# Cores 4 to 7 run one common program: the shared tile's rows reordered per core, with rotary rows and mask tables as data

### Which function is being tuned?

```python
def _masked_softmax(s, q_pos, k_pos):
    mask = (k_pos[None, :] // CHUNK) <= (q_pos[:, None] // CHUNK)
    return jax.nn.softmax(jnp.where(mask, s, -jnp.inf), axis=-1)
...
h = _rmsnorm(x, norm_a[l])
q, k, v, g = jnp.split(h @ w_in_a[l], [A_QK, 2 * A_QK, 2 * A_QK + A_WIDTH], axis=-1)
q = _rope(q.reshape(b, s, 2 * A_HEADS, A_HEAD_DIM), pos)
k = _rope(k.reshape(b, s, 2 * A_HEADS, A_HEAD_DIM), pos)
...
a = p[:, :, 0] - lam * p[:, :, 1]
return jnp.einsum('bhqk,bkhe->bqhe', a.astype(v.dtype), v)
```

### Which lines change?

There are five bodies in place of eight: cores 4 to 7 run one body, in which each treats its quarter as rows 0 to 31 of tile 7. The launch gives each core its role's number. For cores 4 to 7 the host puts the core's own rows ahead of the others in tile 7 of `x`, `xT` and the rotary table, the rest of the same 64-row chunk behind them. The mask tables of tile 7 become data: its score mask spans all 128 keys of the tile in place of the last 64, and 128 more columns of the column table are loaded.

```diff
-OWN = [[SAMPLE, 0], [1, 2, 3], [4, 5], [6], [7], [7], [7], [7]]
+ROLES = [[SAMPLE, 0], [1, 2, 3], [4, 5], [6], [7]]
+ROLE_OF = [0, 1, 2, 3, 4, 4, 4, 4]
+OWN = [ROLES[r] for r in ROLE_OF]
...
+def block_mask(pe, consts, out, bank, n, whole, rows):
+
+    if whole:
+        pe.matmul(out[:, bank, n - P:n], rows, consts["mask_k"][:, 64:64 + P], start=False, stop=False)
+    else:
+        pe.matmul(out[:, bank, n - 64:n], rows, consts["mask_k"][:, 0:64], start=False, stop=False)
...
-        MASK_K = 64 + (9 * P if role.sample else 0)
+        MASK_K = 64 + (9 * P if role.sample else P if role.shared else 0)
...
-                        pe.matmul(sc[:, bank, n - 64:n], consts["mask_q"][:, 0:P], consts["mask_k"][:, 0:64],
-                                  start=False, stop=False)
+                        whole = t == role.shared
+                        block_mask(pe, consts, sc, bank, n, whole, consts["mask_q"][:, P:2 * P] if whole else consts["mask_q"][:, 0:P])
...
-                        first, count = (p * P + role.row0, R) if ch else (p * P, P)
+                        first, count = p * P, R if ch else P
...
-    def branch(core):
-        if core == 0:
+    def branch(role):
+        if role == 0:
             build(nc, dram, Role(0))
             return
-        with nc.If(number == core):
-            build(nc, dram, Role(core))
+        with nc.If(number == role):
+            build(nc, dram, Role(role))
         with nc.Else():
-            branch(core - 1)
-
-    branch(CORES - 1)
+            branch(role - 1)
+
+    branch(len(ROLES) - 1)
...
+def own_rows_first(arrays, core):
...
+    order = sorted(range(P), key=lambda n: (n // rows != mine // rows, n // 64 != mine // 64, n))
...
+    mq[0, P:2 * P][chunk == 0] = 1.0
+    mk[0, 64:64 + P][chunk == 1] = -1e30
+    cs = arrays["cs"].reshape(P, TILES, 96).copy()
+    cs[:, tile, :] = cs[order, tile, :]
...
+    maps = [{**{f"in_{k}": a for k, a in own_rows_first(arrays, core).items()}, "in_core": np.full((1, 1), ROLE_OF[core], np.int32)}
+            for core in range(CORES)]
```

More of the change, by code:

```diff
@@ L46, with __init__ @@
 class Role:
-    def __init__(self, core):
-        self.core = core
-        self.own = OWN[core]
+    def __init__(self, number):
+        self.number = number
+        self.own = ROLES[number]
         self.tiles = self.own if SAMPLE in self.own else list(range(max(self.own) + 1))
-        sharing = [c for c in range(CORES) if OWN[c] == self.own]
-        self.copies = len(sharing)
+        self.copies = ROLE_OF.count(number)
         self.rows = P // self.copies
-        self.row0 = sharing.index(core) * self.rows
+        self.shared = max(self.own) if self.copies > 1 else None
         self.own_at = [self.tiles.index(t) for t in self.own]
@@ L64, in named @@
     def named(self, name):
-        return f"core{self.core}_{name}"
+        return f"core{self.number}_{name}"
     def place(self, slot):
@@ L648, in _ @@
             dve.wait_ge(masks_loaded, 32)
+            own_mask = P if role.shared else 0
             dve.tensor_copy(consts["mask_q"][:, 0:2 * P], masks[:, 0:2 * P])
             dve.tensor_copy(consts["mask_q"][:, 2 * P:3 * P].rearrange("p (c n) -> p c n", c=role.copies),
-                            masks[:, role.row0:role.row0 + role.rows].unsqueeze(1).to_broadcast([P, role.copies, role.rows]))
+                            masks[:, own_mask:own_mask + role.rows].unsqueeze(1).to_broadcast([P, role.copies, role.rows]))
             dve.tensor_copy(consts["mask_k"][:, 0:MASK_K], masks[:, 2 * P:]).then_inc(masks_ready, 1)
@@ L1245, in _ @@
             for j, t in enumerate(role.own):
-                sp.dma_start(cs[0:R, j, :], dram["cs"][role.row0:role.row0 + R, t * 96:(t + 1) * 96]).then_inc(cs_loaded, 16)
+                sp.dma_start(cs[0:R, j, :], dram["cs"][0:R, t * 96:(t + 1) * 96]).then_inc(cs_loaded, 16)
             for k in range(2):
@@ L1510, in scores @@
                     elif k0 + n == (t + 1) * P:
-                        pe.matmul(sc[:, bank, n - 64:n], consts["mask_q"][:, 2 * P:3 * P], consts["mask_k"][:, 0:64],
-                                  start=False, stop=False)
+                        block_mask(pe, consts, sc, bank, n, t == role.shared, consts["mask_q"][:, 2 * P:3 * P])
                     q = qrT[:, j, h, :].rearrange("p h n -> p (h n)")
@@ L1658, in own_x1 @@
         def own_x1(t):
-            return dram["x1"][t * P + role.row0:t * P + role.row0 + role.rows, :]
+            return dram["x1"][t * P:t * P + role.rows, :]
         gate = far(ctx, "gate_b", [P, OWNED, D], F32) if OWNED > 1 else None
@@ L1723, in build_all @@
 def build_all(nc, dram):
-    number = nc.values_load(dram["core"], min_val=0, max_val=CORES - 1, skip_runtime_bounds_check_because="the launch gives each core its number")
-    def branch(core):
-        if core == 0:
+    number = nc.values_load(dram["core"], min_val=0, max_val=len(ROLES) - 1, skip_runtime_bounds_check_because="the launch gives each core the number of its role")
+    def branch(role):
+        if role == 0:
             build(nc, dram, Role(0))
             return
-        with nc.If(number == core):
-            build(nc, dram, Role(core))
+        with nc.If(number == role):
+            build(nc, dram, Role(role))
         with nc.Else():
-            branch(core - 1)
-    branch(CORES - 1)
+            branch(role - 1)
+    branch(len(ROLES) - 1)
 def tables():
@@ L1761, in tables @@
             "small": np.tile(np.array([[-0.5, EPS]], f), (P, 1)), "cs": np.ascontiguousarray(cs)}
+def own_rows_first(arrays, core):
+    import numpy as np
+    copies = ROLE_OF.count(ROLE_OF[core])
+    if copies == 1:
+        return arrays
+    tile, rows = max(OWN[core]), P // copies
+    mine = (core - ROLE_OF.index(ROLE_OF[core])) * rows
+    order = sorted(range(P), key=lambda n: (n // rows != mine // rows, n // 64 != mine // 64, n))
+    tokens = np.arange(TOK)
+    tokens[tile * P:(tile + 1) * P] = tile * P + np.array(order)
+    chunk = np.array(order) // 64
+    mq, mk = arrays["mask_q"].copy(), arrays["mask_k"].copy()
+    mq[:, P:2 * P], mk[:, 64:64 + P] = 0.0, 0.0
+    mq[0, P:2 * P][chunk == 0] = 1.0
+    mk[0, 64:64 + P][chunk == 1] = -1e30
+    cs = arrays["cs"].reshape(P, TILES, 96).copy()
+    cs[:, tile, :] = cs[order, tile, :]
+    return {**arrays, "x": arrays["x"][tokens], "xT": np.ascontiguousarray(arrays["xT"][:, tokens]), "mask_q": mq, "mask_k": mk,
+            "cs": cs.reshape(P, TILES * 96)}
 def kernel(x_prompt, x_sample, cache_k_a, cache_v_a, cache_ckv, cache_kpe, norm_a, w_in_a, lam_a, subln_a, w_out_a,
@@ L1814 @@
     build_all(nc, dram)
-    maps = [{**{f"in_{k}": a for k, a in arrays.items()}, "in_core": np.full((1, 1), core, np.int32)} for core in range(CORES)]
+    maps = [{**{f"in_{k}": a for k, a in own_rows_first(arrays, core).items()}, "in_core": np.full((1, 1), ROLE_OF[core], np.int32)}
+            for core in range(CORES)]
     results = run(nc, maps, core_ids=list(range(CORES))).results
```

### What does the profiler show before the change?

One profiled execution on the slowest core, in us unless ns is written; L12 is line 12 of the kernel. 1 busy time (PEld: TensorE's weight loads), 2 busy tenths in 40 slices (PEclk: granted clock), 3 DMA queues, 4 the chain that ended last, 5 costly groups with the idle time before them and its releaser, 6 DMA issues. The chain is left out here.

```text
span 869.1 us, 12785 instructions; the slowest of 8 cores (734.7 to 869.1 us)
## 1 busy us (share of the span) xinstructions
PE 778.1 (90%) x4132; PEld 631.6 (73%) x4132; DVE 490.0 (56%) x1121; ACT 454.0 (52%) x1299; POOL 257.0 (30%) x530
## 2 busy tenths in 40 slices
PE   0589999999999999999999999996599997897775
PEld 0367888888888888888888888885488886875562
DVE  0467766766675765675665666565243433356614
ACT  0477656565665565665665666565233332346523
POOL 0055434434434434433434444342100000220000
PEclk9989999999999999999999999998699998798898
DMA  0964111111111111111111111110543230745401
GB/s 15 258 214 143 37 46 31 46 38 46 31 40 43 46 38 37 40 52 32 46 35 37 42 47 37 42 36 13 157 124 112 59 101 26 236 131 162 170 0 40
DMA packets 55381, 62.75 MB, mean 72 GB/s; under 512 B 7216, under 2 KB 39728, under 8 KB 55280
## 3 DMA queue, kind: packets, MB, share of 16 engines
q1 hardware_dynamic: 55280, 61.58, 23.7%
HBM read 55.50 MB, written 6.06 MB: 71 GB/s over the span
## 5 line engine op out<-in xcount | busy, mean ns | idle before, releaser
L102 PE MATMUL core_a_pj<-core_wide_h,core_a_xTh 128*128 128x512 f32 x512 | 215.6, 421 | 29.1 <-DVE core_wide_l L535 29.1
L103 PE MATMUL core_a_pj<-core_wide_l,core_a_xTh 128*128 128x512 f32 x512 | 204.2, 399 | 0.0
L104 PE MATMUL core_a_pj<-core_wide_h,core_a_xTl 128*128 128x512 f32 x512 | 204.1, 399 | 0.0
L102 PEld LDWEIGHTS core_a_pj<-core_wide_h,core_a_xTh 128*128 128x128 f32 x512 | 97.6, 191 | 47.5 <-issue 29.0
L470 ACT ACTIVATE core_a_p<-core_a_sc,core_a_nmax 128x256 f32<-128x256 f32 (+7 forms) x128 | 94.1, 739 | 56.4 <-DVE core_a_nmax L576 55.7
L104 PEld LDWEIGHTS core_a_pj<-core_wide_h,core_a_xTl 128*128 128x128 f32 x512 | 97.4, 190 | 24.2
L103 PEld LDWEIGHTS core_a_pj<-core_wide_l,core_a_xTh 128*128 128x128 f32 x512 | 97.8, 191 | 17.8
L456 ACT ACTIVATE core_a_aT<-core_a_tr 128x512 f32<-128x512 f32 (+2 forms) x96 | 47.1, 491 | 120.0 <-PE core_a_tr L362 120.0
L576 DVE TENSOR_REDUCE core_a_nmax<-core_a_sc 128x1 f32<-128x256 f32 (+7 forms) x128 | 93.5, 752 | 9.6 <-PE core_a_sc L346 8.3
L676 POOL TENSOR_TENSOR core_a_roped<-core_a_xcos,core_a_xsin 128x128 f32<-128x128 f32 x128 | 83.0, 667 | 45.3 <-DVE core_a_xsin L623 45.3
L346 PE MATMUL core_a_sc<-core_a_km,core_a_ql 128*128 128x384 f32 (+4 forms) x192 | 76.3, 398 | 0.0
(11 more groups left out here) (190 smaller groups left out, 1436.9 us busy)
## 6 DMA issues: line engine op xcount, KB each, us to landing
core_a_raw<-in_w_in_a SPq DMA_DIRECT2D x64, 256.0 KB, 2.8
core_p_raw<-in_w_b SPq DMA_DIRECT2D x24, 192.0 KB, 3.3
core_a_xraw<-in_xT SPq DMA_DIRECT2D x8, 512.0 KB, 5.8
core_oin<-in_x SPq DMA_DIRECT2D x8, 512.0 KB, 6.5
scratch_o<-core_a_og SPq DMA_DIRECT2D x64, 64.0 KB, 1.5
core_oin<-scratch_o SPq DMA_DIRECT2D x8, 512.0 KB, 5.1
core_oa_x<-in_x SPq DMA_DIRECT2D x8, 512.0 KB, 3.9
core_w_out_b<-in_w_out_b SPq DMA_DIRECT2D x2, 2048.0 KB, 14.8
```

The lines of the kernel that those rows point to most:

```text
L102: pe.matmul(out, stat[0], mov[0], start=first, stop=False)
L103: pe.matmul(out, stat[0], mov[1], start=False, stop=False)
L104: return pe.matmul(out, stat[1], mov[0], start=False, stop=last)
```

### How long did it take before?

| | |
|---|---|
| time, median of 3 runs | 869.56 us (868.77 to 873.27) |
| span of the profiled execution (core 4, the slowest) | 869.1 us |
| spans of cores 0 to 7 | 734.7, 745.1, 861.3, 834.5, 869.1, 861.4, 855.8, 850.7 us |
| start of the first matmul on cores 0 to 7 | 53.71, 47.72, 38.52, 33.88, 29.07, 23.36, 17.69, 10.40 us |
| PE busy on core 4 | 778.1 us (90%) |
| VectorE / ScalarE busy on core 4 | 490.0 us (56%) / 454.0 us (52%) |
| granted TensorE clock, cores 4 to 7 | 0.963 to 0.966 |

### What was expected?

Core 4's late start was taken to set the time. Core 7's start of 10.4 us plus 840.3 behind it gave 850.7; with small allowances for mask and colliding loads, 851.5 us was forecast, 847.5 to 857 in 8 of 10 cases.

### Did it help?

The kernel after takes 862.06 us (median; 860.85 to 864.11), the ratio to before is 0.99 (95% interval 0.9871 to 0.9929). It became faster by about 1%, where some 2% were forecast. The profiled execution spans 861.0 us, against 869.1 before. Executions in which the cores of one die show a lower granted clock and run some per cent longer (here one of the kernel before, at 920.35 us) are left out of the ratios.

The account below looks back on a forecast made before the run.

Parts of the forecast that it names:

- The start: First matmul on cores 4 to 7: passing over no body, all begin at core 7's 10.4 us; core 4 began at 29.07.
- Core 2: Next longest core: passes over two bodies in place of five, so 861.3 - 38.52 + 23.36 = 846.1 us, not setting the time.
- The mask and the tables: Tile 7's sixteen mask matmuls twice as wide: at most 3.2 us, rather below 1; wider table off the path, reordered rows free.
- The cost of loading in step: First loads and weight loads behind layer 0 may collide when four cores load in step: 0 to 5 us allowed.
- the 840 us behind the first matmul: Span less start, alike on cores 7 and 4 (840.3 and 840.0 us); 840.3 was added to the new start.
- The warning that the prediction gave: Lockstep stretches loads or lowers the clock on all four cores by more than 18 us, ending near 875; slower: 0.02.

### Where the prediction was right, and where it failed

**The start: right.** The prediction held that a core begins later the more bodies it passes over in the nest of branches, and that cores 4 to 7 would all begin like core 7 before, at 10.4 us. They begin at 11.1 to 12.6 us, and core 4, which had begun at 29.07, gains 17.6 us there. Core 2 was reckoned at 846.1 us from its new place in the nest and measured 846.8. The Trainium skill, in "Runtime: NRT & Kernel Launch", section "Instruction fetch mechanics", says that a taken branch whose target lies outside the instruction window stops the engine for a fetch; the ladder of the starts before (10.40, 17.69, 23.36, 29.07 us on cores 7 to 4) agrees, though no run here shows the fetch itself.

**The mask and the tables: right.** Less than 1 us was expected of the wider mask, and it costs 0.4 us (sixteen matmuls of 230 ns in place of 203). With a body per core put back and all else of the change kept, the kernel took 870.67 us, a ratio of 0.9986 (0.9959 to 1.0013) to before, and the four cores needed 840.1 us on average behind their first matmul, against 839.1 before. The new body is slower by some 1 us at most.

**The cost of loading in step: mis-sized, and this is the step that failed.** The prediction took the 840 us behind the first matmul for a property of the work and added up 10.4 + 840.3 = 850.7 us. For loads that collide it allowed 0 to 5 us, and its number, 851.5 (847.5 to 857), lies only 0.8 us above that sum; the kernel took 862.06. Measured, the four cores start 1.3 us later on average than core 7 did (11.7 against 10.4), and they need 6.0 us more behind that than the 840.3 of the sum. (Their own average before was 839.1, so 7.2 us more than that.) The time is that of the slowest core, and in the profiled execution this one lies another 3.0 us above the mean of the four, 858.0 us; in the other three executions it was 1.0 to 4.7 us. So 850.7 + 1.3 + 6.0 + 3.0 = 861.0 us. The warning that the prediction gave, a lockstep that stretches the loads by more than the 18 us that the start gives back, had the right mechanism at somewhat over half of that size: the span ended 10.3 us above the sum.

**The main cause is that neighbouring cores, 4 with 5 and 6 with 7, load at the same moment.** With the changed program and cores 5 and 7 set to other work, cores 4 and 6, still in step with each other, took 850.0 and 849.3 us. With core 7 alone set to other work, core 6 took 851.0 us, and cores 4 and 5, beside it on the same die and in step with it, took 860.5 and 857.1. So neither the die as a whole nor the clock of the die costs the time, and it is not the body. Between core 4 and core 6 of that run, which execute the same instructions, 6.1 of the 9.5 us arise before the first value matmul of layer 0 (45.0 against 38.9 us). There a 512 KB token load lands in 7.7 us in place of 5.9, and a 256 KB weight load in 6.7 in place of 5.1. Another 1.7 us come at the hand-over to the output projection, where TensorE waits for one load of heads' outputs, 8.9 us in place of 7.3 (7.4 on core 5, which loses nothing there). Between the end of that projection and the first scores of layer 1 come 2.2 us, which were not followed to single loads, though the loads there land later too (the 768 KB ones in 10.4 us in place of 7.4). Layer 0's heads add nothing: core 4 moves 44 GB/s from 50 to 590 us.

The stretches behind the first matmul, averaged over cores (us, from the start of one group of matmuls to the next):

| stretch up to | before | a body per core put back | after | neighbour at other work |
|---|---|---|---|---|
| first value matmul of layer 0 | 29.5 | 30.6 | 32.3 | 28.4 |
| last value matmul of layer 0 | 554.1 | 554.1 | 554.3 | 553.9 |
| first output projection | 11.3 | 11.5 | 11.8 | 11.0 |
| last output projection | 102.4 | 103.0 | 103.3 | 103.2 |
| first score of layer 1 | 89.6 | 88.8 | 91.9 | 90.7 |
| end | 52.2 | 52.1 | 52.7 | 52.6 |
| sum | 839.1 | 840.1 | 846.3 | 839.9 |

The first three columns are cores 4 to 7; the last is cores 4 and 6 with 5 and 7 at other work, and core 6 with 7 at other work. Against cores whose neighbour is at other work, 3.9 of the 6.4 us of loss lie ahead of the first value matmul. Against the staggered cores of the same body it is 1.7 of 6.2, and 3.1 lie ahead of layer 1. The stagger, 5.7 us between cores 4 and 5 and 7.3 between 6 and 7 before, was thus not free of loss at the opening, but its sum is no longer than that of the cores alone. A trace with staggered cores has no row that prices the lockstep.

The granted clock of core 4, in the run with core 7 alone at other work, fell to a mean of 0.89 between 15 and 45 us, where core 6 had 1.00. The fall by itself is not what costs the time: with cores 5 and 7 at other work, core 6 had 0.89 in that stretch too and reached its first value matmul at 38.6 us, as early as the core with its full clock (38.9). Core 4's TensorE had stood 1.8 us up to 18.0 us, waiting for the split tokens, before its matmuls slowed; but core 6 stood 3.2 us up to 24.8 without a fall, so what made the clock fall is open.

The Trainium skill, in "HBM Reference", section "Specifications (TRN2)", says that the two cores of a pair share one memory domain, about 358 GB/s for each when both stream. The runs agree that pairs are what matters: from 8 to 15 us core 6, whose neighbour moved 21 GB/s there, got 350 GB/s. They differ in the size: cores 4 and 5, with both loading, got 250 and 259 GB/s, well below that share. These loads go in small packets, 8665 of core 4's 10865 in the first 46 us under 2 KB; whether that is the reason was not tested.

Left open: which part that a pair shares slows the packets (the memory, or the way to it) was not told apart. Each core's times count from its own first instruction, so that the cores are launched at the same moment is inferred, not read from a trace.

### What carries over to other kernels?

Where cores do equal work at staggered starts, the stagger may be hiding collisions: taking it away gives back the late starts and takes something for loading in step. Price that before counting the gain, for pairs of neighbouring cores above all, and in the stretches where loads end the waits; here 17.6 us of start on the slowest core turned into 8.1 us of the profiled span. When equal programs start together, giving them to cores of different pairs would be the first thing to try; here it was only shown with part of the work left out.

### What did the runs show of the hardware that was not expected?

Two neighbouring cores that load at once got 250 and 259 GB/s from 8 to 15 us, some 510 between them, while a third core on the same die, in step with both, got 350. In the changed kernel, where both pairs load in step, the four cores got 245, 255, 228 and 270 GB/s in that stretch; core 7 before, ahead of its neighbour by 7.3 us, got 351. The DMA engines were less busy, not more, in the slowed core (share 0.65 at 166 GB/s against 0.77 at 236 over the first 15 us): per GB/s that is 0.0039 of the share against 0.0033, so a byte held an engine some 20% longer. And a distance of 5.7 and 6.9 us between two neighbours' starts, with a body per core put back, was enough to bring the work behind the first matmul from 846.3 us back to 840.1.
